# Weights read in contiguous chunks, and keys projected in 512-column products

## What was changed

The host cuts w_in into four pieces of 1024 columns, one below the other, so that each chunk of 128 rows is one contiguous block of 512 KB. The eight casts of w_out move from VectorE to ScalarE, with a semaphore of their own. The keys of a pair of heads are projected by eight products of 512 columns into one bank; an eviction writes the even tiles to K and the odd ones to a scratch KS, and two transfers on SyncE's queue move each half of KS to the other half of the partitions of K. The 64 doubled key columns of W go. The estimated clock of the list is changed in its lags and in the times at which weights are taken to land.

```diff
-LAG = {"ev": 0.1, ..., "fke": 0.1, "fqe": 0.1, "qsw2": 1.2, ..., "rt": 3.0, ..., "xm": 5.3, ..., "xl": 7.4, "x3": 14.0, "sd": 0.1, ..., "og": 1.2, "om": 1.0, ..., "xr": 6.21, ..., "ogate": 5.0}
+LAG = {"ksw": 0.6, "ev": 0.05, ..., "fke": 1.3, "fqe": 0.7, "qsw2": 1.8, ..., "rt": 3.3, ..., "xm": 5.6, ..., "xl": 8.6, "x3": 12.8, "sd": 0.7, ..., "og": 0.9, "om": 2.2, ..., "xr": 6.81, ..., "ogate": 5.6}
...
         elif name == "fk":
             at(e + LAG["fke"], "fke", *a)
+            at(e + LAG["ksw"], "ksw", *a)
...
-    cost_of = dict(..., fk=(4, 0.45), mp=(1, 0.7))
+    cost_of = dict(..., fk=(4, 0.43), mp=(1, 0.7))
...
-        landed.append(12 + 1.9 * j)
+        landed.append(28 + 2.4 * j)
...
-    clock[0] = 12.5
+    clock[0] = 27.0
...
+        def new_keys(p, q):
+            c0 = p * (NT // 2) * 128 + 2 * q * 128
+            return ap(KK, c0, N_K + 512, [N_K + 256 * (p % 2) - c0, 2], [128, 2], [1, 128])
...
+                elif s[0] == "ksw":
+                    gi, p = s[1], s[2]
+                    q = gi % NQS
+                    freed(e, "fk", gi, p)
+                    e.dma_start(out=K[0:64, 1, p, 2 * q:2 * q + 2, :].rearrange("p a b -> p (a b)"), in_=KS[64:128, p % 2, :]
+                                ).then_inc(d_k[p % 2], 16)
+                    e.dma_start(out=K[64:128, 1, (p - 1) % 4, 2 * q:2 * q + 2, :].rearrange("p a b -> p (a b)"),
+                                in_=KS[0:64, p % 2, :]).then_inc(d_k[p % 2], 16)
...
-                    for m in range(4 * j, 4 * j + 4):
-                        odd, kc = m // 8, m % 8
-                        c0 = FK + 64 * odd + 128 * p
-                        ins = e.matmul(bank("fk", gi, p)[:, 256 * odd:256 * odd + 256], lhsT=W[:, kc, c0:c0 + 128],
-                                       rhs=uT[:, kc, :].rearrange("p (a b c) -> p a b c", a=2, b=2)[:, :, odd, :],
-                                       start=(kc == 0), stop=(kc == 7))
+                    proj("fk", (gi, p), j, bank("fk", gi, p)[:, :], lambda kc: W[:, kc, FK + p * 128:FK + (p + 1) * 128],
+                         lambda kc: uT[:, kc, :])
...
+                    if kind == "d0" and h == 0:
+                        for m in range(2):
+                            e.wait_ge(d_k[m], 64 * (gi + 1))
...
-                        e.dma_start(out=slot(j), in_=win_d[kc * 128:(kc + 1) * 128, SRC[piece]:SRC[piece] + 1024]
-                                    ).then_inc(c_w[j % N_SLOT], 16)
+                        r0 = (j - 1) * 128
+                        e.dma_start(out=slot(j), in_=wch_d[r0:r0 + 128, :]).then_inc(c_w[j % N_SLOT], 16)
+                elif s[0] == "wc" and s[1] == "o":
+                    ...
+                    e.activation(out=WO[:, kc, :], in_=slot(j), func=AF.Copy, scale=0.5).then_inc(casto, 1)
...
+                    if 2 * gi + p // 2 > 0:
+                        e.wait_ge(d_k[p % 2], 32 * (2 * gi + p // 2))
...
-                    e.activation(out=K[:, :, p, 2 * q:2 * q + 2, :].rearrange("p a b c -> p a (b c)"),
-                                  in_=bank("fk", gi, p)[:, :].rearrange("p (a b) -> p a b", a=2),
+                    e.activation(out=new_keys(p, q),
+                                  in_=bank("fk", gi, p)[:, :].rearrange("p (k o c) -> p o k c", k=2, o=2),
...
-                        if piece == "fqk":
-                            e.tensor_scalar(out=W[:, kc, FK + 512:FK + 576], in0=slot(j)[:, 512:576],
-                                            scalar1=g1t[:, kc:kc + 1], scalar2=None, op0=ALU.mult)
```

More of the change, by code:

```diff
@@ L21 @@
 N_CORES = 8
-FQ, FK, FV, FZ, RQ, RK, RV, RZ, FF, W_COLS = 0, 512, 1088, 1600, 2112, 2624, 3136, 3648, 4160, 4168
+FQ, FK, FV, FZ, RQ, RK, RV, RZ, FF, W_COLS = 0, 512, 1024, 1536, 2048, 2560, 3072, 3584, 4096, 4104
 SRC = dict(fqk=0, fvz=1024, ff=2048, rqk=2056, rvz=3080)
@@ L31 @@
 N_SLOT = 6
-LAG = {"ev": 0.1, "ea": 0.1, "qsw": 0.2, "ffa": 0.1, "lf": 2.0, "cume": 0.05, "cumv": 1.5, "fke": 0.1, "fqe": 0.1, "qsw2": 1.2, "fve": 0.1, "fzt": 0.05, "fzg": 1.8, "rke": 0.7, "rkp": 2.7, "rqe": 0.1, "rqp": 1.5, "rt": 3.0, "kdp": 2.8, "cs": 1.8, "rve": 0.65, "rzt": 0.05, "rzg": 1.2, "xt": 0.1, "xs": 4.4, "xm": 5.3, "xn": 6.5, "xl": 7.4, "x3": 14.0, "sd": 0.1, "gn1": 0.4, "gn2": 4.0, "sta": 0.7, "stc": 1.5, "osq": 0.05, "og": 1.2, "om": 1.0, "of": 2.8, "ys": 4.7, "xr": 6.21, "mt": 0.2, "ep": 0.3, "fzgate": 2.2, "ogate": 5.0}
+LAG = {"ksw": 0.6, "ev": 0.05, "ea": 0.1, "qsw": 0.2, "ffa": 0.1, "lf": 2.0, "cume": 0.05, "cumv": 1.5, "fke": 1.3, "fqe": 0.7, "qsw2": 1.8, "fve": 0.1, "fzt": 0.05, "fzg": 1.8, "rke": 0.7, "rkp": 2.7, "rqe": 0.1, "rqp": 1.5, "rt": 3.3, "kdp": 2.8, "cs": 1.8, "rve": 0.65, "rzt": 0.05, "rzg": 1.2, "xt": 0.1, "xs": 4.4, "xm": 5.6, "xn": 6.5, "xl": 8.6, "x3": 12.8, "sd": 0.7, "gn1": 0.4, "gn2": 4.0, "sta": 0.7, "stc": 1.5, "osq": 0.05, "og": 0.9, "om": 2.2, "of": 2.8, "ys": 4.7, "xr": 6.81, "mt": 0.2, "ep": 0.3, "fzgate": 2.2, "ogate": 5.6}
 def make_consts(seq_len):
@@ L263, in part_a @@
         return a, [("rkv", g0 + 3), ("ro", g0 + 3)]
-    cost_of = dict(ff=(4, 0.45), cum=(1, 0.8), rs=(1, 0.25), ro=(1, 0.47), rkv=(1, 0.25), fk=(4, 0.45), mp=(1, 0.7))
+    cost_of = dict(ff=(4, 0.45), cum=(1, 0.8), rs=(1, 0.25), ro=(1, 0.47), rkv=(1, 0.25), fk=(4, 0.43), mp=(1, 0.7))
     def run(fill, gi):
@@ L384, in build_nc @@
     x_d = nc.dram_tensor("x", [NTOK, D_MODEL], F32, kind="ExternalInput").ap()
-    win_d = nc.dram_tensor("w_in", [D_MODEL, D_IN], F32, kind="ExternalInput").ap()
+    wch_d = nc.dram_tensor("w_ch", [4 * D_MODEL, 1024], F32, kind="ExternalInput").ap()
     wout_d = nc.dram_tensor("w_out", [D_MODEL, D_MODEL], F32, kind="ExternalInput").ap()
@@ L419, in build_nc @@
             CHUNK[(piece, kc)] = len(CHUNK)
+    N_IN = CHUNK[("o", 0)]
     CAST_AFTER = {}
@@ L437, in build_nc @@
         WO = sb("WO", [128, 8, D_MODEL], BF16)
-        K = sb("K", [128, 2, 4, NT // 2, 128], BF16)
+        N_K = 2 * 4 * (NT // 2) * 128
+        KK = sb("K", [128, N_K + 512], BF16)
+        K = KK[:, 0:N_K].rearrange("p (a b c d) -> p a b c d", a=2, b=4, c=NT // 2)
+        KS = KK[:, N_K:N_K + 512].rearrange("p (a b) -> p a b", a=2)
         VAF = sb("VA", [128, NT * FOX_HEADS * 65], BF16)
@@ L498, in build_nc @@
         c_w = [sem(f"c_w{k}") for k in range(N_SLOT)]
-        castd = sem("castd")
+        castd, casto = sem("castd"), sem("casto")
         d_x0 = [sem(f"d_x0_{k}") for k in range(4)]
@@ L503, in build_nc @@
         d_mt = [sem(f"d_mt{k}") for k in range(2)]
+        d_k = [sem(f"d_k{k}") for k in range(2)]
         d_qsw = [sem(f"d_qsw{k}") for k in range(2)]
@@ L537, in x_in, with cast @@
             return gfox[:, 2 * (g - 2):2 * (g - 1), :].rearrange("p a b -> p (a b)")
+        def cast(e, j):
+            if j < N_IN:
+                e.wait_ge(castd, j + 1)
+            else:
+                e.wait_ge(casto, j - N_IN + 1)
         def xd_of(g):
@@ L712, in _ @@
                     gi, p, j = s[1], s[2], s[3]
[L713 to L716, removed]
-                    for m in range(4 * j, 4 * j + 4):
-                        odd, kc = m // 8, m % 8
-                        c0 = FK + 64 * odd + 128 * p
-                        ins = e.matmul(bank("fk", gi, p)[:, 256 * odd:256 * odd + 256], lhsT=W[:, kc, c0:c0 + 128],
-                                       rhs=uT[:, kc, :].rearrange("p (a b c) -> p a b c", a=2, b=2)[:, :, odd, :],
-                                       start=(kc == 0), stop=(kc == 7))
-                    if j == 3:
-                        ins.then_inc(pb_full[USE[("fk", gi, p)] % 3], 1)
+                    if j == 0 and gi == 0:
+                        e.wait_ge(castd, CAST_AFTER["fqk"])
+                    proj("fk", (gi, p), j, bank("fk", gi, p)[:, :], lambda kc: W[:, kc, FK + p * 128:FK + (p + 1) * 128],
+                         lambda kc: uT[:, kc, :])
                 elif s[0] == "fq":
@@ L739, in _ @@
                     if g == 0 and j == 0 and half == 0:
-                        e.wait_ge(castd, CAST_AFTER["o"])
+                        cast(e, len(CHUNK) - 1)
                     if j == 0 and half == 0:
@@ L833, in _ @@
                     if j >= N_SLOT:
-                        e.wait_ge(castd, j - N_SLOT + 1)
+                        cast(e, j - N_SLOT)
                     if piece == "ff":
@@ L839, in _ @@
                     else:
-                        e.dma_start(out=slot(j), in_=win_d[kc * 128:(kc + 1) * 128, SRC[piece]:SRC[piece] + 1024]
-                                    ).then_inc(c_w[j % N_SLOT], 16)
+                        r0 = (j - 1) * 128
+                        e.dma_start(out=slot(j), in_=wch_d[r0:r0 + 128, :]).then_inc(c_w[j % N_SLOT], 16)
+                elif s[0] == "wc" and s[1] == "o":
+                    kc = s[2]
+                    j = CHUNK[("o", kc)]
+                    e.wait_ge(c_w[j % N_SLOT], 16 * (j // N_SLOT + 1))
+                    e.activation(out=WO[:, kc, :], in_=slot(j), func=AF.Copy, scale=0.5).then_inc(casto, 1)
```

(19 more changed lines are left out.)

## The computation

```python
def reference(x, pre_norm_gain, w_in, fox_forget_bias, w_out, post_norm_gain):
    # x (16, 4096, 1024) f32, w_in (1, 1024, 4104), w_out (1, 1024, 1024)
    u = rms_norm(h, pre_norm_gain[layer])
    proj = jnp.einsum('bsd,de->bse', u, w_in[layer])
    fq, fk, fv, fz, ff, rq, rk, rv, rz = jnp.split(proj, split_points, axis=-1)
    # fox: 8 heads of 64, causal, with a forget gate; ret: 4 heads of 128, chunks of 64
    fox = forgetting_attention(fq, fk, fv, ff + fox_forget_bias)   # softmax(qk/8 + c[t] - c[s]) v
    fox = fox * jax.nn.silu(fz)
    ret = retention(rq, rk, rv)                                    # rotary, decay, group norm
    ret = ret * jax.nn.silu(rz)
    mixed = jnp.concatenate([fox, ret], axis=-1)
    out = jnp.einsum('bse,ed->bsd', mixed, w_out[layer])
    h = h + rms_norm(out, post_norm_gain[layer])
```

## Where the time went without the edit

| | before |
|---|---|
| median of 3 runs | 2223.15 us (2221.38 to 2329.8) |
| profiled execution, its own time | 2219.06 us |
| its span, slowest core | 2217.5 us (cores 2204.9 to 2217.5) |
| granted clock of the cores | 0.975 to 0.981 |
| TensorE, matmul | 2008.8 us busy, 91% |
| ScalarE | 1496.4 us, 67% |
| VectorE | 1130.5 us, 51% |
| GpSimd | 595.6 us, 27% |
| chain that ended last | PE 67%, DMA 9%, issue 8%, DVE 7%, ACT 5% |
| key projection, 1024 products of 256 columns | 137.9 us busy |
| load of a w_in chunk, 512 KB | 15.6 us from issue to landing |
| load of a w_out chunk, 512 KB | 9.6 us from issue to landing |

### Profiler output for the unedited kernel

How to read it: one execution, slowest core, us unless ns; L and a number is a source line. 1 busy time by engine, 2 the same in 40 slices (tenths; PEclk the granted TensorE clock), 3 DMA queues, 4 the chain that set the end, 5 groups by cost and what they waited for, 6 DMA issues and landing times.

```text
span 2217.5 us, 57407 instructions; the slowest of 8 cores (2204.9 to 2217.5 us)
## 1 busy us (share of the span) xinstructions
PE 2008.8 (91%) x18752; PEld 999.2 (45%) x18752; DVE 1130.5 (51%) x2986; ACT 1496.4 (67%) x1958; POOL 595.6 (27%) x839
## 2 busy tenths in 40 slices
PE   3578898999999999999998989899999999999997
PEld 2234454545454454444443535454545445444443
DVE  2473746475554644534426564647555464453344
ACT  1133455676777878989973445567677787897995
POOL 0132414141321402302304241414132140230221
PEclk9789999999999999999999999999999999999999
DMA  8952525242332413313314252525233231320212
GB/s 189 203 136 57 126 66 125 59 121 63 90 89 58 102 41 82 89 25 84 83 27 130 78 121 61 120 60 127 62 90 89 68 92 44 83 75 16 65 43 78
DMA packets 248174, 189.24 MB, mean 85 GB/s; under 512 B 201296, under 2 KB 217936, under 8 KB 247888
## 3 DMA queue, kind: packets, MB, share of 16 engines
q1 hardware_dynamic: 241984, 164.56, 29.6%
q10 hardware_dynamic: 5904, 21.01, 4.6%
HBM read 95.34 MB, written 33.55 MB: 58 GB/s over the span
## 4 chain that ended last, share of the span: by engine, by line
PE 67%; DMA 9%; issue 8%; DVE 7%; ACT 5%; POOL 3%; DVEq 0%; SPq 0%; POOLq 0%; ACTq 0%
PE pb L653 32%; PE sc L787 12%; PE O L821 12%; PE pb L720 5%; ACT PT L944 4%; DMA VA<-w_in 3%; PE sc L798 2%; DMA xd<-x 1%; DMA RT<-rot 1%; DMA y<-xd 1%; DVE mm L1074 1%; DMA uT<-xn 1%; DMA gfox<-x 1%; DVE mixed L1173 1%; DVE mm L1072 1%
## 5 line engine op out<-in xcount | busy, mean ns | idle before, releaser
L944 ACT ACTIVATE PT<-sc,B 128x1024 bf16<-128x1024 f32 x896 | 972.9, 1114 | 221.2 <-PE O L821 114.5
L653 PE MATMUL pb<-W,uT 128*128 128x512 bf16 x3072 | 804.5, 386 | 75.9 <-DVE mm L1074 43.0
L821 PE MATMUL O<-VA,PT 128*128 128x65 bf16 x8448 | 429.5, 195 | 23.6 <-ACT PT L944 12.0
L821 PEld LDWEIGHTS O<-VA,PT 128*128 128x128 bf16 x8448 | 338.2, 98 | 222.2 <-issue 176.2
L787 PE MATMUL sc<-QS,K 64*128 64x512 bf16 (+1 forms) x1152 | 405.0, 374 | 29.5 <-ACT PT L944 25.5
L789 PE MATMUL sc<-QSW,K 64*128 64x512 bf16 (+1 forms) x1152 | 406.6, 375 | 0.0
L653 PEld LDWEIGHTS pb<-W,uT 128*128 128x128 bf16 x3072 | 257.3, 99 | 329.6 <-issue 138.0
L1197 POOL TENSOR_TENSOR rot<-mm 128x256 bf16<-128x256 f32 x128 | 93.6, 731 | 1021.4 <-DVE mm L1074 1021.4
L653 PE MATMUL pb<-WO,mixT 128*128 128x512 bf16 x1024 | 265.1, 381 | 3.9 <-DVE mm L1074 3.5
L787 PEld LDWEIGHTS sc<-QS,K 64*128 64x128 bf16 x1152 | 95.1, 93 | 370.0 <-issue 360.3
L947 ACT ACTIVATE PT<-sc 128x1024 bf16<-128x1024 f32 x128 | 131.1, 1025 | 108.3 <-PE sc L798 90.0
(11 more groups left out here) (103 smaller groups left out, 2199.4 us busy)
## 6 DMA issues: line engine op xcount, KB each, us to landing
x_s<-x SPq DMA_DIRECT2D x62, 512.0 KB, 3.7
xd<-x SPq DMA_DIRECT2D x62, 512.0 KB, 3.9
y<-xd SPq DMA_DIRECT2D x61, 512.0 KB, 2.7
VA<-w_in ACTq DMA_DIRECT2D x32, 512.0 KB, 15.6
QSW<-QS SPq DMA_DIRECT2D x128, 64.0 KB, 2.0
cst<-cossin SPq DMA_DIRECT2D x64, 96.0 KB, 2.0
VA<-w_out ACTq DMA_DIRECT2D x8, 512.0 KB, 9.6
gfox<-x SPq DMA_DIRECT2D x4, 512.0 KB, 11.5
```

Of the source, the lines that this page charges most:

```text
L653: ins = e.matmul(out, lhsT=lhsT(kc), rhs=rhs(kc), start=(kc == 0), stop=(kc == 7))
L821: ins = e.matmul(O[:, c0:c0 + 65], lhsT=PT[:, n % 2, b * 512 + t * 128:b * 512 + (t + 1) * 128], rhs=VA[:, 2 * k + b, h, :], start=(begin ...
L944: e.activation(out=PT[:, n % 2, :], in_=sc[n % 2][:, :], func=AF.Exp, scale=0.125, bias=B[:, k, h:h + 1]).then_inc(expd, 1)
```

## Measured

Change in run time: -2.7%.

| | before | after |
|---|---|---|
| median of 4 runs | 2223.04 us (2221.38 to 2329.8) | 2163.82 us (2160.36 to 2381.79) |
| ratio, 95% interval | | 0.9731 [0.9708, 0.9753] |
| profiled execution, its own time | 2219.06 us | 2166.04 us |
| its span, slowest core | 2217.5 us | 2164.5 us |
| granted clock of the cores | 0.975 to 0.981 | 0.980 to 0.990 |

The medians include runs in which one die ran slowly; the ratios leave those out. The kernel is 2.7% faster, 59 us of the median. TensorE has only 7 us less to do in the profiled execution; the rest is time in which it no longer waits.

What follows compares the result with a forecast made beforehand. The prediction took TensorE to bound the kernel behind the first 220 us and the weights to bound the first 110 us. Its sum was 2223 - 24 (keys) - 12 (start) = 2187 us, with a range of 2158 to 2214 us.

Steps and rivals of the forecast that it cites:

- TensorE as the bound behind the start: Behind the first 220 us: TensorE bounds the kernel, so matmul time taken away there should come off the time.
- The keys, 24 us: Key projections: 6.9 us per group in place of 8.9, 32 us over 16 groups, three quarters of it counted.
- The start, 12 us: Start of the kernel: faster weight chunks 5 us, casts moved and key casts dropped 5 us, new list 2 us.
- a tenth more speed: Loads of w_in at the start: if contiguous chunks run a tenth faster, three waits give back 5 us.
- much higher rate: Other branch for the chunks at the start: the start alone gives 25 us, time about 2170 us; no chance of its own.
- The list of the start and the casts: Start: new list 2 us; eight casts moved to ScalarE and extra key casts dropped, some 5 us.
- pushed later: Each group: a later list position, as alternative cause of the strongest rival's wait of some 4 us.
- The strongest rival: Each group waits some 4 us for moved odd tiles or a later list position, 64 us, about 2250 us; no own chance.

## Looking back

### Why the prediction held in its range and missed in its terms

The measured outcome, 2223.04 to 2163.82 us, ratio 0.9731 [0.9708, 0.9753], has two main causes, neither of them the key products. The first is that the weights load faster, now that their rows no longer lie 16416 bytes apart: with the loads alone put back to the wide matrix the ratio was 0.9875, 32 us of the 59. The second is the new lags of the work list, the times by which it takes an operation to follow the product that feeds it: with the lags alone put back the ratio was 0.9833, 23 us. Each of these two is uncertain by some 7 us. The forecast was 2187 us, with 2158 to 2214 us as the range. The time lies in the range, but 23 us below the forecast. That it lies there is luck in part: of the 36 us forecast, the 24 us of the keys didn't come, and the lags, which had no term, brought 23. The outcome that it held likeliest, a time within 2% with a chance of 0.60, didn't come either; what came, more than 2% faster, had 0.36.

**TensorE as the bound behind the start: borne out, but not its use.** TensorE was busy 443.45 of 460 us from 440 to 900 us before and 446.69 after. Over the whole kernel its busy time fell by 7 us and the span by 53 us, so what was won was idle time of TensorE. Whether matmul time taken away comes off the time wasn't put to the test, as the change took hardly any away.

**The keys, 24 us: wrong.** The prediction took 139 ns for a product of 256 columns and 216 ns for one of 512, and so a gain of 2.0 us for each group. With the key products alone put back the kernel took 3 us more (0.9745 [0.9725, 0.9765]), which is no measurable difference. The two prices came from stretches with different clocks. The burst of 256-column products ran at a granted clock of 0.78, partly at 1.2 GHz, after TensorE had been busy 1.65 of the 5.2 us before it; the 512-column products beside it had 1.00. In a stretch at 1.00 the kernel before issues 20 products of 256 columns in 2.36 us, 109 to 110 ns apart, and two of them cost what one of 512 does, about 217 ns. The Trainium skill, "TensorE: Matmul & The Clock Gate", section "Back-to-back issue gap", gives the isolated gap between two products with the array warm: 262 cycles for 256 columns and 518 for 512. The trace agrees with these, with 109 and 217 ns at 2.4 GHz, though its products stand in a dense stream with a weight load before each; the 131 ns that the same section gives for 512 columns in such a stream are not seen here, and the measurement decides. What halves is the number of the keys' weight loads, and those run beside the products: with the key products put back the loads were busy 994.0 us in place of 943.7 us, for those 3 us.

**The start, 12 us: right in its mechanism, mis-sized.** The prediction saw that the transfers of the weights bound the first 110 us, and gave them 5 us, on the guess of a tenth more speed; they were worth 32 us. In the same 20 us stretch the DMA engines moved 216 GB/s from the wide matrix and 311 GB/s from one with aligned rows, on the slowest core of each, and a chunk landed in 14.7 against 8.6 us. The guess had no row behind it, although one was at hand: the chunks of w_out, whose rows are aligned and contiguous, landed in 9.6 us beside 15.6 us for those of w_in, from the same queue into the same slots. The DMA engines were as full while they came, at a higher rate:

```profile
40.00:97.00 57.00, 38.24 (x184) 19.89 (x185) 21.37 (x35) 9.20 (x20) 2.99 (x4) 0.85 1.02 208
110.00:122.00 12.00, 6.15 (x30) 2.54 (x31) 4.88 (x13) 1.39 (x2) 0.00 (x0) 0.52 1.05 335
```

These are stretches of the kernel before with w_in and with w_out in flight; the last two numbers are DMA share and GB/s. The prediction's branch of a "much higher rate", with 25 us for the start and about 2170 us (its own terms give 2174), was nearer, and was not made the likeliest case.

Contiguity isn't needed for the rate. A matrix of 4160 columns, whose rows stay 16640 bytes (65 x 256) apart, gave 0.9739 [0.9710, 0.9767], the same as contiguous chunks; the pitch of w_in, the distance from one row to the next, is 16416 bytes, 64.125 x 256, so that most rows start off a multiple of 256. That the starting addresses make the difference, and not the distance of the rows as such, is the likeliest reading and not shown, since both changed together. The Trainium skill, "DMA: Bandwidth & Descriptors", section "How a descriptor splits into AXI transactions", has the rule: a transaction must start at a 256-byte boundary, so a descriptor that starts elsewhere costs an extra, partly wasted one. By that rule an estimate for a row of 4096 bytes is 17 transactions in place of 16, some 6%. The direction agrees with the runs, the size doesn't: 311 against 216 GB/s is 44%, and the measurement decides. Why it costs that much more is open.

**The list of the start and the casts: small.** With the old landing times and start time of the list alone the kernel took 3 us more (0.9746 [0.9724, 0.9767]), within the noise; the 2 us given to it can't be told from nothing. The casts of w_out on ScalarE weren't tried alone. The terms measured one by one, 32 + 23 + 3 + 3 = 61 us, leave nothing for them beside the 59 us in all, but the error of such a sum is above 10 us, so the 5 us that the prediction gave to the casts are neither shown nor excluded.

**The lags: left out, 23 us.** The sum has a term for the list of the start and none for the lags, without a reason. The prediction named a list position "pushed later" only as a danger. Later was the gain. The rows of the kernel before had the sign of it: VectorE stood 20.6 us at the retention scores' product and 20.0 us at the eviction of keys, waiting for TensorE, from 200 us on. In the changed kernel with the old lags it stood 30.9 us at the retention scores' product and 20.9 us at the eviction of keys, each time for work that TensorE hadn't done yet, and everything behind them in VectorE's list waited too; with the new ones the first wait is gone and the second is 8.7 us. TensorE's wait for the rotary products that free its banks fell from 38.4 to 27.8 us, and its score products' wait for ScalarE from 28.2 to 22.9 us; that is 16 of the 23 us, and the rest isn't traced to a wait. The page of before showed the largest of these, 46.5 us for the rotary products. Three parts of the lags were put back separately: the output part (6 us), the retention scores (8 us), the keys and queries (9 us). They add up to the whole, but each is uncertain by 7 to 9 us and four lags were in none of them, so no single decisive lag was found. With the old lag of the retention scores TensorE's wait for the rotary products rose from 23.8 to 31.1 us, which fits its 8 us; for the keys and queries no such wait was found.

**The strongest rival, a wait of 4 us in each group for the moved tiles: it didn't come.** The transfers of 32 KB land in 1.9 us. Key evictions on VectorE waited 4.9 us for them in all after the first 200 us, and no score product shows a wait for them. In the crowded start one such transfer does stand in the chain, with 8 us. The later positions in the list, the other half of that rival, brought the time down.

### What to carry to other kernels

Price an operation from a stretch whose granted clock is full, and compare two sizes only at the same clock: halving the number of the key products at equal columns in all saved nothing that could be measured. Where loads bound a stretch, look at the byte address at which each row starts, and compare the landing time with that of an aligned load in the same queue; here padding the pitch did as much as contiguous chunks. In a kernel with fixed lists, look for an engine that holds at an operation whose input isn't ready: placing such operations 0.6 to 1.2 us later, with the other new lags, was worth 23 us here.

### What the runs showed of the hardware that was not expected

While rows of 4096 bytes were loaded into 128 partitions, from 60 to 80 us, each core moved 216 to 226 GB/s when their pitch was 16416 bytes, at a DMA share (the mean busy share of the core's 16 DMA engines) of 1.00 to 1.02, and 252 to 347 GB/s at a share of 0.86 to 0.99 when it was 16640 bytes; all eight cores load at the same time. With contiguous chunks core 4 moved 331 GB/s at a full share:

```profile
60.00:80.00 20.00, 16.61 (x77) 7.40 (x77) 11.52 (x19) 4.16 (x6) 1.73 (x2) 1.00 1.01 331
```

So a full DMA share doesn't say that the bytes couldn't move faster.

TensorE's mean granted clock was a little higher after the change, 0.980 to 0.990 over the cores in place of 0.975 to 0.981.
